# A hybrid decoder trunk: opening and joints reordered, and the index sum shared out over three engines

### What is the reference?

```python
def reference(x, positions, ...):            # x (8, 2048, 1024) float32
    x = x + retention(rmsnorm(x, attn_norm[0]), ...)         # 4 heads, chunks of 128
    x = x + sq_relu_mlp(rmsnorm(x, mlp_norm[0]), ...)        # square(relu(h @ w_up)) @ w_down, 1024 -> 4096 -> 1024
    x = x + sparse_attention(rmsnorm(x, attn_norm[1]), ...)  # 8 heads over the 256 best keys
    return x + sq_relu_mlp(rmsnorm(x, mlp_norm[1]), ...)

# in sparse_attention: the index score of each query (t) and key (s), 8 index heads of 64
rel = relu(einsum('bqhd,bsd->bqhs', qi, ki))
score = einsum('bqhs,bqh->bqs', rel, w)      # then causal mask, top 256, attention over them
```

### Which lines change?

- The index sum: head 0 stays a VectorE product. Heads 1 to 3 go through a ScalarE Relu out of PSUM into one of two buffers and then a fused VectorE product and sum in place. Heads 4 to 7 stay as all were, a VectorE product and a GpSimd addition, with two buffers in place of three.
- The opening: the query projections of the first step, then the sines, then the second group of norms, then the rest of the projections, then value and gate. The sines of the next groups are taken a little into the step before; the angles have two buffers.
- The deal: the stage ahead of each half's first selection gets a `need` of 28 in place of 12 and begins its index units at 0.75 of it, not 0.45; the last stage gets 14 more.
- The joints: six tail units of layer 0's MLP go ahead of `dp1`, with the first transposed loads; twelve units of layer 1's first half are held until after the second half of the attention.
- Loads of the weights that were cast ahead (`cw`) are split in two units each and share semaphores. `CAST1` is off, so layer 1's weights are not cast ahead.

```diff
-ACT_HEADS = ()
+ACT_HEADS = (1, 2, 3)
+CAST1 = False
@@ retention_units
-    out = [("ret0",)] + first_norms(0)
-    out += proj_units(0) + vg(0) + first_norms(1)
+    Q = proj_units(0)
+    out = [("ret0",)] + first_norms(0) + Q[:2] + [("tsin", 0)] + first_norms(1) + Q[2:3] + Q[3:] + vg(0)
...
+        if s < 3:
+            C = C[:2] + [("tsin", s + 1)] + C[2:]
@@ sparse_stages
-        streams = [(u, lo, 1.0) for u, lo in ((X, 0.0 if m >= 0 else 0.45), (B, 0.0), (C, 0.12)) if u]
+        streams = [(u, lo, 1.0) for u, lo in ((X, 0.0 if m >= 0 else 0.75), (B, 0.0), (C, 0.12)) if u]
         if m < 0:
-            need += 12.0
+            need += 28.0
+        elif m == npair:
+            need += 14.0
@@ make_plan
-    P.add("dp1")
-    P.extend([("ht", 1, 0, i) for i in range(4)])
+    P.extend([("ht", 1, 0, i) for i in range(4)] + m0b_t[:6] + [("dp1",)])
+    m0b_t = m0b_t[6:]
...
     P.extend(m1a[:6])
-    P.extend(deal(m1a[6:], D1))
+    held = len(m1a) - 12
+    P.extend(deal(m1a[6:held], D1))
     P.add("dend")
     P.extend([("ht", 1, 1, i) for i in range(5, HT)] + [("xm", 1, 1, t) for t in range(HT)])
-    P.extend(m1a_t + m1b + m1b_t)
+    P.extend(m1a[held:] + m1a_t + m1b + m1b_t)
@@ act_program, "ix" of heads 1 to 3
-            if a:
-                act.wait_ge(sem["ix_a"], a)
-            act.activation(out=b["rx"][:, 0:w], in_=ps[X.bank[(kind, n)][0]][:, 0:w],
+            if a >= 2:
+                act.wait_ge(sem["ix_d"], X.fused[a - 2] + 1)
+            act.activation(out=b["rx%d" % (a % 2)][:, 0:w], in_=ps[X.bank[(kind, n)][0]][:, 0:w],
                            func=AF.Relu).then_inc(sem["ix_a"], 1)
@@ dve_program, "ix"
+            elif hi in ACT_HEADS:
+                a = X.ixa[n]
+                dve.wait_ge(sem["ix_a"], a + 1)
+                dve.wait_ge(sem["ix_d"], X.ixd[n])
+                dve.scalar_tensor_tensor(out=sc, in0=b["rx%d" % (a % 2)][:, 0:w], scalar=weight, in1=sc,
+                                         op0=ALU.mult, op1=ALU.add).then_inc(sem["ix_d"], 1)
             else:
                 r = X.ri[n]
-                if r >= 3:
-                    dve.wait_ge(sem["ix_p"], r - 2)
+                dve.wait_ge(sem["ix_pe"], n + 1)
+                if r >= 2:
+                    dve.wait_ge(sem["ix_p"], r - 1)
@@ pool_program, "ix"
-        elif kind == "ix" and key[2] > 0:
+        elif kind == "ix" and key[2] > 3:
```

More of the change, by code:

```diff
@@ L110, in bc_last @@
     return ap2d.unsqueeze(2).to_broadcast([ap2d.shape[0], ap2d.shape[1], m])
-SEMS = """cw0 cw1 cw2 cw3 cw4 cw5 cw6 cw7 c_id c_mem c_pos0 c_pos1 c_pos2 c_pos3 c_inv c_dec c_gate c_gain0 c_gain1 c_gain2 c_gain3 c_inva c_invi c_gq c_gk c_gki
+SEMS = """cw0 cw1 cw2 cw3 cx0 cx1 cx2 cx3 c_id c_mem c_pos0 c_pos1 c_pos2 c_pos3 c_inv c_dec c_gate c_gain0 c_gain1 c_gain2 c_gain3 c_inva c_invi c_gq c_gk c_gki
 tab_d tab_a ld_x0 ld_x1 ld_x2 ld_x3 nrm_a nrm_p nrm_d nrm_t nrm_h nst0 nst1
@@ L185, in retention_units @@
         if 2 <= s < 10:
-            out.append(("cw", s - 2))
+            out.append(("cw", 0, s - 2, 0))
+            out.append(("cw", 0, s - 2, 1))
         if s == 12:
@@ L421, in make_plan @@
     D0 = [(sparse_proj(0, True), 75.0)] + [(u, nd) for u, nd in sparse_stages(0)]
+    if CAST1:
+        for g in range(NG):
+            i = (0, 0, 1, 2, 3, 3, 4, 5)[g]
+            lo = (0.1, 0.55, 0.1, 0.2, 0.1, 0.55, 0.2, 0.1)[g]
+            D0[i] = (merge((D0[i][0], 0.0, 1.0), ([("cw", 1, g, 0), ("cw", 1, g, 1)], lo, lo + 0.4)), D0[i][1])
     D0[1] = ([("ds", 0)] + D0[1][0], D0[1][1])
@@ L553, in place @@
     at(62 * K, "tm0 tm1 tm2 tm3", [128, 512], F32)
-    at(70 * K, "ta", [128, 512], F32)
+    at(70 * K, "ta0", [128, 512], F32)
+    at(148 * K, "ta1", [128, 512], F32)
     at(72 * K, "tki", [128, 512], I32)
@@ L565, in place @@
     at(138 * K, "posi", [128, S], I32)
-    at(146 * K, "posf", [128, S], F32)
+    at(146 * K, "posf", [128, 512], F32)
     at(146 * K, "oT0 oT1", [128, 16, 128], BF16)
@@ L620, in place @@
     o = at(o, "xb", [128, D], F32)
-    o = at(o, "ri0 ri1 ri2 rx", [128, 512], F32)
+    o = at(o, "ri0 ri1 rx0 rx1", [128, 512], F32)
     o = at(o, "nm0 nm1", [128, S], BF16)
@@ L875, in act_program @@
     for kind, n, key in P.units:
-        if kind == "tab":
+        if kind == "tsin":
             tb = key[0]
@@ L879, in act_program @@
                 act.wait_ge(sem["tab_d"], 15 * tb + 8 + 7 * i)
-                act.activation(out=b[nm][:, tb * 512:(tb + 1) * 512], in_=b["ta"],
+                act.activation(out=b[nm][:, tb * 512:(tb + 1) * 512], in_=b["ta%d" % i],
                                func=AF.Sin).then_inc(sem["tab_a"], 1)
@@ L987, in act_program @@
             w = min(qt * 128 + 128, (kb + 1) * 512) - kb * 512
-            r, a = X.ri[n], X.ixa[n]
+            a = X.ixa[n]
             act.wait_ge(sem["ix_pe"], n + 1)
-            if a:
-                act.wait_ge(sem["ix_a"], a)
-            act.activation(out=b["rx"][:, 0:w], in_=ps[X.bank[(kind, n)][0]][:, 0:w],
+            if a >= 2:
+                act.wait_ge(sem["ix_d"], X.fused[a - 2] + 1)
+            act.activation(out=b["rx%d" % (a % 2)][:, 0:w], in_=ps[X.bank[(kind, n)][0]][:, 0:w],
                            func=AF.Relu).then_inc(sem["ix_a"], 1)
-            if r >= 3:
[L995 to L998, removed]
         elif kind == "it" and key[0] % 2 == 1:
@@ L1057, in dve_program @@
                 dve.wait_ge(sem["c_inv"], 16)
-            chained("tab_d", dve.tensor_copy(out=b["posf"][:, sl], in_=b["posi"][:, sl]))
+            chained("tab_d", dve.tensor_copy(out=b["posf"], in_=b["posi"][:, sl]))
             for i in range(2):
-                if tb or i:
-                    dve.wait_ge(sem["tab_a"], 2 * tb + i)
-                chained("tab_d", dve.tensor_scalar(out=b["ta"], in0=b["posf"][:, sl], scalar1=b["inv"][:, 0:1],
+                if tb:
+                    dve.wait_ge(sem["tab_a"], 2 * tb - 1 + i)
+                chained("tab_d", dve.tensor_scalar(out=b["ta%d" % i], in0=b["posf"], scalar1=b["inv"][:, 0:1],
                                                    scalar2=(math.pi / 2 if i else 0.0), op0=ALU.mult, op1=ALU.add))
-                reduce_angle("tab_d", b["ta"], b["tki"], b["tkf"])
+                reduce_angle("tab_d", b["ta%d" % i], b["tki"], b["tkf"])
         elif kind == "n1":
@@ L1210, in dve_program @@
             dve.wait_ge(sem["c_neg"], 32)
-        elif kind == "ix" and key[2] not in ACT_HEADS:
+        elif kind == "ix":
             qt, kb, hi = key
@@ L1214, in dve_program @@
             src = ps[X.bank[(kind, n)][0]][:, 0:w]
-            dve.wait_ge(sem["ix_pe"], n + 1)
+            sc = b["sc%d" % (qt % 4)][:, kb * 512:kb * 512 + w]
+            weight = b["wall"][:, qt, hi:hi + 1]
             if hi == 0:
[L1217 to L1220, removed]
+                dve.wait_ge(sem["ix_pe"], n + 1)
+                if kb == 0 and qt >= 7 and qt % 2 == 1:
+                    dve.wait_ge(sem["it_a"], X.it_end[qt - 4])
+                dve.tensor_scalar(out=sc, in0=src, scalar1=0.0, scalar2=weight, op0=ALU.max,
+                                  op1=ALU.mult).then_inc(sem["ix_d"], 1)
+            elif hi in ACT_HEADS:
+                a = X.ixa[n]
+                dve.wait_ge(sem["ix_a"], a + 1)
+                dve.wait_ge(sem["ix_d"], X.ixd[n])
+                dve.scalar_tensor_tensor(out=sc, in0=b["rx%d" % (a % 2)][:, 0:w], scalar=weight, in1=sc,
+                                         op0=ALU.mult, op1=ALU.add).then_inc(sem["ix_d"], 1)
             else:
                 r = X.ri[n]
-                if r >= 3:
-                    dve.wait_ge(sem["ix_p"], r - 2)
-                dve.tensor_scalar(out=b["ri%d" % (r % 3)][:, 0:w], in0=src, scalar1=0.0,
-                                  scalar2=b["wall"][:, qt, hi:hi + 1], op0=ALU.max,
-                                  op1=ALU.mult).then_inc(sem["ix_d"], 1)
+                dve.wait_ge(sem["ix_pe"], n + 1)
+                if r >= 2:
+                    dve.wait_ge(sem["ix_p"], r - 1)
+                dve.tensor_scalar(out=b["ri%d" % (r % 2)][:, 0:w], in0=src, scalar1=0.0, scalar2=weight,
+                                  op0=ALU.max, op1=ALU.mult).then_inc(sem["ix_d"], 1)
         elif kind == "pre":
@@ L1366, in pool_program @@
         elif kind == "cw":
[L1367 to L1371, removed]
+            l, g, isdn = key
+            if isdn:
+                src = I["mlp_w_down"][l][g * FG:(g + 1) * FG, :].rearrange("(j p) n -> p j n", p=128)
+            else:
+                src = I["mlp_w_up"][l][:, g * FG:(g + 1) * FG].rearrange("(k p) f -> p k f", p=128)
+            pool.dma_start(out=X.cw[(l, g, isdn)], in_=src).then_inc(sem["%s%d" % (("cw", "cx")[l], g // 2)], 16)
         elif kind == "wor4":
@@ L1419, in pool_program @@
                 pool.wait_ge(sem["up_pe"], P.n("up", prev[0] // 2, prev[0] % 2, prev[1], 1, NJ - 1) + 1)
-            if k < 2:
-                pool.wait_ge(sem["cw%d" % g], 32)
```

(22 more changed lines are left out.)

### What does the profiler show before the change?

How to read it: one execution, slowest core, us unless ns; L and a number is a source line. 1 busy time by engine, 2 the same in 40 slices (tenths; PEclk the granted TensorE clock), 3 DMA queues, 4 the chain that set the end, 5 groups by cost and what they waited for, 6 DMA issues and landing times.

```text
span 2557.6 us, 38534 instructions; the slowest of 8 cores (2523.4 to 2557.6 us)
## 1 busy us (share of the span) xinstructions
PE 2078.5 (81%) x9136; PEld 863.6 (34%) x9136; DVE 1375.2 (54%) x2300; ACT 949.3 (37%) x1866; POOL 1042.0 (41%) x1171
## 2 busy tenths in 40 slices
PE   3679898799899996978897657687786885688999
PEld 1334343344334432422333223222232332233444
DVE  3554444344327853657767235679877675403344
ACT  2444444323211122524456424315354656651111
POOL 2335454323223333765452106777655550002432
PEclk8789999999999997988898888898897997898999
DMA  7448986544962744252122756523223130318552
GB/s 161 95 62 108 127 121 80 99 124 132 220 180 78 187 131 164 84 131 77 58 87 74 134 166 171 109 46 53 49 50 66 38 57 21 69 55 196 106 84 84
DMA packets 255119, 264.52 MB, mean 103 GB/s; under 512 B 146880, under 2 KB 204608, under 8 KB 250688
## 3 DMA queue, kind: packets, MB, share of 16 engines
q0 software_dynamic: 73440, 113.55, 26.5%
q1 hardware_dynamic: 181472, 148.52, 21.1%
HBM read 243.18 MB, written 82.31 MB: 127 GB/s over the span
## 4 chain that ended last, share of the span: by engine, by line
PE 57%; DVE 12%; issue 9%; DMA 9%; ACT 6%; POOL 4%; SPq 2%; DVEq 1%; ACTq 0%; POOLq 0%
PE ps L802 14%; PE ps L813 13%; PE ps L750 6%; PE ps L790 4%; PE ps L729 3%; PE ps L824 3%; DMA og_ret<-arena 3%; PE ps L867 3%; PE ps L856 2%; PE ps L844 2%; PE ps L847 2%; PE ps L858 2%; PE ps L837 2%; DVE arena L1142 2%; ACT arena L1010 2%
## 5 line engine op out<-in xcount | busy, mean ns | idle before, releaser
L813 PE MATMUL ps<-arena 128*128 128x512 bf16 x2048 | 504.2, 396 | 91.2 <-DVE arena L1142 45.1
L802 PE MATMUL ps<-arena 128*128 128x512 bf16 x2048 | 479.4, 389 | 42.8 <-DMA arena<-hn_m 23.4
L1142 DVE TENSOR_TENSOR arena<-arena,ps 128x512 f32<-128x512 f32 x512 | 338.3, 682 | 226.8 <-PE ps L813 217.5
L1439 POOL TENSOR_TENSOR arena<-arena 128x512 bf16<-128x512 f32 x256 | 271.9, 1066 | 402.7 <-ACT arena L944 389.6
L1493 POOL TENSOR_TENSOR arena<-arena 128x512 f32<-128x512 f32 (+3 forms) x280 | 309.6, 1106 | 249.9 <-DVE arena L1225 232.6
L944 ACT ACTIVATE arena<-ps 128x512 f32<-128x512 f32 x256 | 151.6, 595 | 577.9 <-PE ps L802 547.7
L813 PEld LDWEIGHTS ps<-arena 128*128 128x128 bf16 x2048 | 196.9, 100 | 352.0 <-issue 150.1
L802 PEld LDWEIGHTS ps<-arena 128*128 128x128 bf16 x2048 | 198.8, 100 | 297.8 <-issue 81.2
L750 PE MATMUL ps<-arena 128*128 128x512 bf16 x1024 | 247.7, 392 | 25.9 <-ACT arena L909 16.1
L1022 ACT ACTIVATE arena<-ps 128x512 bf16<-128x512 f32 x272 | 155.5, 593 | 154.7 <-PE ps L847 154.0
L1225 DVE TENSOR_SCALAR arena<-ps,arena 128x512 f32<-128x512 f32 (+3 forms) x280 | 181.7, 664 | 51.5 <-PE ps L837 29.3
(11 more groups left out here) (119 smaller groups left out, 2600.4 us busy)
## 6 DMA issues: line engine op xcount, KB each, us to landing
xs<-arena SPq DMA_DIRECT2D x48, 512.0 KB, 3.1
arena<-xs SPq DMA_DIRECT2D x48, 512.0 KB, 7.2
arena<-x SPq DMA_DIRECT2D x32, 512.0 KB, 4.8
arena<-cwu POOLq DMA_DIRECT2D x16, 1024.0 KB, 6.5
arena<-cwd POOLq DMA_DIRECT2D x16, 1024.0 KB, 5.6
arena<-mlp_w_up POOLq DMA_DIRECT2D x16, 1024.0 KB, 9.3
arena<-mlp_w_down POOLq DMA_DIRECT2D x16, 1024.0 KB, 9.2
arena<-ret_w_in POOLq DMA_DIRECT2D x8, 1024.0 KB, 26.1
```

What stands on the lines that cost most here:

```text
L802: ins = pe.matmul(out=ps[bk][:], lhsT=wup[:, kk, j * 128:(j + 1) * 128], rhs=hT[:, kk, tb * 512:(tb + 1) * 512], start=(kk == 0), stop=(kk ...
L813: ins = pe.matmul(out=ps[bk][:], lhsT=b["uT"][:, j, t * 128:(t + 1) * 128], rhs=wdn[:, j, half * 512:(half + 1) * 512], start=(j == 0), st ...
L1142: dve.tensor_tensor(out=xs, in0=xs, in1=ps[X.bank[(kind, n)][0]][:], op=ALU.add).then_inc(sem["dn_d"], 1)
L1439: pool.tensor_tensor(out=b["uT"][:, j, tb * 512:(tb + 1) * 512], in0=r, in1=r, op=ALU.mult).then_inc(sem["up_p"], 1)
```

### What were the times without the change?

| | |
|---|---|
| time, median of 3 runs | 2560.12 us (2549.26 to 2782.11) |
| the profiled execution | 2559.14 us, span of the slowest core 2557.6 us |
| granted TensorE clock, slowest core | 0.912 |
| TensorE matmul busy | 2078.5 us (81%) |
| VectorE busy | 1375.2 us (54%) |
| GpSimd busy | 1042.0 us (41%) |
| ScalarE busy | 949.3 us (37%) |
| a ScalarE pass over 128x512 float32 from PSUM (L944) | 595 ns |
| busy of the 64 us from 0 | TensorE 23.9, DMA share 0.78 |
| busy of the 60 us from 1500 (a joint) | TensorE 26.9 us, clock 0.72 |

### What did the forecast say?

The prediction took TensorE to bound most of the kernel and VectorE the mixed stages. Its terms, 15 + 22 + 12 + 5 = 54 us, were cut to 46 us for new waits, giving 2514 us, from 2468 to 2562.

### Did it help?

About level: a run takes 0.38% more time than it did.

The changed kernel takes 2568.3 us (median of 15 runs), 1.0038 times the kernel before, with a 95% interval of 1.002 to 1.0056. The forecast was 2514 us, 2468 to 2562. The profiled execution has a span of 2563.9 us on its slowest core, 2557.6 us before.

What follows compares the result with a forecast made beforehand.

Steps and rivals of the forecast that it cites:

- Opening: Start of the kernel: second norms made while weights arrive and later sines cut TensorE's waits for norms and value copy, 15 us.
- Holes ahead of the first index matmuls: TensorE's 38.9 us of waits for stored queries: need of 28 and later start put MLP units there, winning 22 us.
- Joints: TensorE's 23.4 us of waits for transposed norms: twelve held units and six tail units cover 12 us together.
- Index sum: Index operations: GpSimd loses 120 of 280 additions, VectorE's load does not fall, ScalarE gets 120 Relus; some 5 us net.
- The rival: VectorE-bound stages: VectorE waits behind ScalarE's Relus, 1 us for each of 120 heads, ending near 2625 us; slower by over 2%: 0.09.

### Why was the prediction wrong?

The forecast was a gain of 46 us, to 2514 us, with 2562 us as its upper end; the kernel took 2568.3 us, 1.0038 times before. **The main cause: the reordered opening is worth some 30 us and was kept to the end, and two other parts of the change took it back. The larger share of MLP work for the stage ahead of each half's first selection costs 23 to 33 us, and the twelve MLP units held until after the attention cost 10 to 20 us.** With these two put back alone, the changed kernel ran at 2519 to 2543 us. The kernel before with the new opening alone ran at 2523 and 2527 us.

- *Opening, 15 us forecast: won, and more, but in good part by another way than forecast.* The mean core reaches the retention's output projection 24.5 us earlier; with the new opening alone the whole kernel is 0.9877 of before. The forecast took off part of two waits of TensorE, 28.7 us for the norms and 16.1 us for the value copy. The first grew to 34.0 us, the second fell to 5.7 us, and a new one of 6.6 us stands on the sines. What the forecast did not count are 12.1 us of waits for weights, which are gone, and the clock: of the 24.5 us, 17.7 are less idle time of TensorE and 6.9 are shorter matmuls. TensorE's granted clock (a mean over time at 2.4 and at 1.2 GHz) rises from 0.79 to 0.92 in the window from 64 us and from 0.88 to 0.92 in the next. The Trainium skill (TensorE: Matmul & The Clock Gate, section "What's actually happening") says that activity releases a throttled clock; the two windows agree, with 41.5 us of busy time at 0.79 and 48.9 us at 0.92.
- *Holes ahead of the first index matmuls, 22 us forecast: the step that failed.* It said that the larger `need` (28 in place of 12) and the later start put MLP work into TensorE's 38.9 us of waiting for the stored keys and queries. They do not: the waits are 43.1 us after. Behind the projection there is one wait for the stored keys and queries, and TensorE takes units in the plan's order; the new units landed behind that wait, between the index matmuls. There TensorE was busy 62 of 71 us, and the stretch grew from 71.5 to 88.2 us on the mean core; with the need put back it is 71.7 us. The step also said that the work came out of stages that VectorE bounds, and so was won. It took one window of the second half (VectorE 54.2 of 60 us) for all stages. In the first half, where most of the loss lies, VectorE is busy 42 to 45 of 60 us and TensorE 47 to 54. And where TensorE's work was taken out, the stages became no shorter, 300 us in place of 301, so nothing was won there either.
- *Joints, 12 us forecast: failed.* TensorE's 23.4 us in two waits for the transposed norms were to be covered, much of the last by the twelve held units and part of the middle one by six tail units. The middle wait, the longer, was 15.7 us and is 16.9 us after. The last is 7.7 us without holding. Holding covered it, and brought 8.4 and 6.2 us of waits for two weight loads that were held along with the matmuls. The stretch behind the attention grew from 249.4 to 273.9 us, and without holding it is 250.7 us, while the second half of the attention gives back only 12.7 us. The middle joint stayed at 68 to 70 us.
- *Index sum, 5 us forecast.* The reason was right: VectorE keeps eight operations a score, and GpSimd's 132 us less of additions went along with 97 us more in which it stands idle for VectorE. The worth is nothing that these runs can tell from zero: with the new opening and the new sum the kernel ran at 2524 to 2531 us, with the new opening alone at 2523 to 2527 us. The fused operation's size was wrong too. It was put at 680 ns, by halving one of twice the columns; it takes 790 ns on the mean for 512 keys, against 745 ns for the product it replaces.
- *The rival, 2625 us,* had VectorE stand 1 us behind each of 120 Relus. It stands behind 33 of them, 42.3 us in total, and most of that replaces waits on TensorE and GpSimd, which fell from 49.4 to 22.8 us. By its own terms the rival's sum is 2560 - 49 + 120 = 2631 us.

Left open: why the stretch between the first and the last output projection of the first half takes 291 to 293 us in four kernels and 297 to 301 us in the others; no single part of the change goes with it in all of them. How the cost of the need divides between the two halves was not tried apart; in the two pairs of kernels that differ in it alone, 25 us lie in the first half, 16 of them in the first index stage. Why the stages that gave up TensorE's work did not become shorter is open too.

### What carries over to other kernels?

Filler work helps only if it stands, in the engine's own order, ahead of the wait that it is to fill. Find the wait in the plan, and count what comes between it and the instruction it releases; a weight in a scheduler says how much work a stage gets, not where. That is read from what failed here and from the held units, which did cover the wait ahead of which they stood; filler moved ahead of the first index matmuls was not tried. When filler moves, look at both ends, stage by stage: work taken out of a stage can turn into idle time there and save nothing, as here, and costs its full length where TensorE has no room. And matmuls that are held back should leave their weight loads where they were.

### What did the runs show of the hardware?

A VectorE operation that reads SBUF can take far longer while GpSimd works, with no semaphore between them. In the changed kernel one fused index operation takes 1.76 us, where the median is 0.75, as a GpSimd multiplication runs beside it (start us, us, engine):

```profile
1321.86 1.76 DVE L1235 SCALAR_TENSOR_TENSOR arena<-arena 128x512 f32<-128x512 f32 x1 [1.49 <-ACT arena L1005]
1322.00 1.05 POOL L1456 TENSOR_TENSOR arena<-arena 128x512 bf16<-128x512 f32 x1
```

In the kernel with only the new opening and the shared index sum, an operation on a single column takes 4.19 us, where the median is 0.22, beside four GpSimd operations back to back:

```profile
1701.91 1.05 POOL L1454 TENSOR_TENSOR arena<-arena 128x512 bf16<-128x512 f32 x1
1701.99 4.19 DVE L1292 SCALAR_TENSOR_TENSOR arena<-arena 128x1 f32<-128x1 f32 x1
1702.91 1.27 POOL L1503 TENSOR_TENSOR arena<-arena 128x512 f32<-128x512 f32 x1
...
1704.14 2.03 POOL L1454 TENSOR_TENSOR arena<-arena 128x512 bf16<-128x512 f32 x2
```

It ends as the last of them does, at 1706.2 us. The same line has such a case in the kernel before, 4.75 us at the longest of 112. The Trainium skill (SBUF — State Buffer, section "Who interferes with whom") describes a port pair that the two engines share as an exclusive lock; the second place agrees. In the first the VectorE operation starts 0.14 us ahead of the GpSimd one, so which of the two held the lock is not seen. It was not tried apart, and nothing in the time of the change is put down to it.
